# Phase turn of the convolution on TensorE, gate chain in pieces, weight casts reordered

## What was changed

The turn of v into the phase layout is made by TensorE: v is kept in one tile V, 16 matmuls with 0/1 weights (slices of `turnw`) write four PSUM banks, and ScalarE and VectorE copy two each to VP. The convolution output of main chunk 0 is turned back in the same way from SBUF to `mix`, so that its trip by DRAM falls away; the other chunks' stays, with one store for each phase. In jobs 0 to 5 of the gate chain the square is made in four pieces and the square root, the product and the scan in two; `gates` comes ahead of the next job's statistics. The casts of w_up's blocks 0 to 3 go straight to SBUF after main chunk 4's projections, and are stored to DRAM from there; of the other twelve, one each is queued in prefix jobs 1 and 2, and the rest later. Four of the eight weight folds of w_in move to GpSimd, and the loads of four of those blocks wait for the second x tile. The squares of the convolution output swap between ScalarE and GpSimd.

```diff
+        def turn_w(i, q):
+
+            return turnw[:, 96 + 128 * i - 32 * q:224 + 128 * i - 32 * q]
...
                     for d in range(SHIFTS):
                         ins = e.matmul(b[:, :n], lhsT=Wph[:, g * SHIFTS + d, :], rhs=VP[:, g, HC + o - d:HC + o - d + n], start=(d == 0), stop=(d == SHIFTS - 1))
                     ins.then_inc(p_dw, 1)
+
+            def turn(c):
+                n = full_n(c) if c < NM - 1 else full_n(c) + HALO
+                for i in range(4):
+                    b = bank("tv", c, i)
+                    if i == 0:
+                        e.wait_ge(v_glu, 4 * c + 4)
+                    for q in range(4):
+                        ins = e.matmul(b[:, :n].rearrange("p (a b) -> p a b", a=4), lhsT=turn_w(i, q), rhs=V[:, :, q:n:4], start=(q == 0), stop=(q == 3))
+                    ins.then_inc(p_tv, 1)
+
+            def turn_back():
+
+                w = MCH[0][1] // 4
+                e.wait_ge(v_yc, 16)
+                for q in range(4):
+                    b = bank("tb", q)
+                    for i in range(4):
+                        ins = e.matmul(b[:, :4 * w].rearrange("p (a b) -> p a b", a=4), lhsT=turn_w(q, i), rhs=vyS[0][:, i:16:4, 0:w], start=(i == 0), stop=(i == 3))
+                    ins.then_inc(p_tb, 1)
 
...
             conv4(0)
+            e.wait_ge(d_wg, 16)
+            gates(0)
             e.wait_ge(d_xp[1], 16)
             stat_p(1)
             xr_p(1)
-            e.wait_ge(d_wg, 16)
-            gates(0)
             for r in (1, 2):
                 conv4(r)
+                gates(r)
                 stat_p(r + 1)
                 xr_p(r + 1)
-                gates(r)
             stat_h(0)
+            e.wait_ge(v_tw, 1)
             for i in range(3):
                 r = i + EARLY
...
+                stat_h(i + 1)
+                turn(i)
                 xr_h(i)
-                stat_h(i + 1)
...
+            stat_h(4)
+            turn(3)
             ln_tiles(0, [6, 7])
             dwconv(0, range(8, 12))
...
             xr_h(4)
+            rms_c0([0, 1])
             gate_h(4)
-            rms_c0()
+            turn(4)
+            rms_c0([2, 3])
...
+            turn_back()
...
                 tables(SET_SQRT)
-                e.wait_ge(g_a2, r + 1)
-                e.activation(out=mb[:, :, :n], in_=mb[:, :, :n], func=AF.Sqrt, scale=-1.0, bias=1.0).then_inc(a_sqrt, 1)
+                k = 4 // job_parts(r)
+                for h in range(job_parts(r)):
+                    e.wait_ge(g_a2, a2_no(r, k * h + k - 1))
+                    e.activation(out=mb[:, k * h:k * h + k, :n], in_=mb[:, k * h:k * h + k, :n], func=AF.Sqrt, scale=-1.0, bias=1.0).then_inc(a_sqrt, 1)
+
+            def turn_copy(c, i):
+                w0, w = phase_cols(c)
+                e.wait_ge(p_tv, 4 * c + i + 1)
+                e.activation(out=VP[:, i:16:4, w0:w0 + w], in_=bank_of("tv", c, i)[:, :4 * w].rearrange("p (a b) -> p a b", a=4), func=AF.Copy).then_inc(a_tv, 1)
+
+            def back_copy(q):
...
                     conv_bias(r, j)
-                rstd_p(r + 1)
                 tables(SET_EXP)
                 if r == 0:
                     e.wait_ge(v_ini, 2)
                     e.wait_ge(v_sqp, 1)
                 for j in range(4):
                     gate_tanh(r, j)
+                tables(SET_LN)
                 for j in range(4):
                     exp_a(r, j)
-                if r == 1:
-                    fold_wb(4)
+                rstd_p(r + 1)
                 if r == 2:
...
 
-            def gate_b(r):
+            def gate_b(r, h):
                 n = job_n(r)
-                e.wait_ge(a_sqrt, r + 1)
+                k = 4 // job_parts(r)
+                e.wait_ge(a_sqrt, part_no(r, h))
                 e.wait_ge(v_u, r + 1)
-                e.scalar_tensor_tensor(out=ti[:, :, :n], in0=ti[:, :, :n], scalar=0.5, in1=mb[:, :, :n], op0=ALU.mult, op1=ALU.mult).then_inc(v_b, 1)
+                e.scalar_tensor_tensor(out=ti[:, k * h:k * h + k, :n], in0=ti[:, k * h:k * h + k, :n], scalar=0.5, in1=mb[:, k * h:k * h + k, :n],
+                                       op0=ALU.mult, op1=ALU.mult).then_inc(v_b, 1)
 
             scans = [0]
...
+                    e.wait_ge(p_tv, 4 * c)
                 if c == NM - 1:
                     if j == 0:
                         e.wait_ge(d_const, 64)
-                        e.tensor_scalar(out=VN[:, :, LASTM // 4:LASTM // 4 + HC], in0=dwst[:], scalar1=2.0, scalar2=None, op0=ALU.mult)
+                        e.tensor_scalar(out=V[:, :, LASTM:LASTM + HALO], in0=dwst[:], scalar1=2.0, scalar2=None, op0=ALU.mult)
...
-                for o, n, s in phase_pieces(c):
-                    ins = e.scalar_tensor_tensor(out=VN[:, 4 * j:4 * j + 4, s:s + n // 4].rearrange("p q s -> p s q"),
-                                                 in0=tg[j % 2][:, o:o + n].rearrange("p (s q) -> p s q", q=4), scalar=1.0,
-                                                 in1=b[:, o:o + n].rearrange("p (s q) -> p s q", q=4), op0=ALU.add, op1=ALU.mult)
+                for o, n, s in v_pieces(c):
+                    ins = e.scalar_tensor_tensor(out=V[:, j, s:s + n], in0=tg[j % 2][:, o:o + n], scalar=1.0, in1=b[:, o:o + n],
+                                                 op0=ALU.add, op1=ALU.mult)
                 ins.then_inc(v_glu, 1)
 
...
             xr_p(0)
-            for j in range(4):
-                conv_cast(0, j)
             for r in range(EARLY):
-                if r == 0:
-                    square_p(1)
-                    xr_p(1)
+                for j in range(4):
+                    conv_cast(r, j)
+                square_p(r + 1)
                 gate_u(r)
-                if r < 2:
-                    square_p(r + 2)
-                    fold_wb(r)
-                else:
-                    fold_wb(3)
+                xr_p(r + 1)
+                if r == 2:
                     norm_h(0)
-                gate_b(r)
-                scan(r)
-                carry(r)
-                if r < 2:
-                    for j in range(4):
-                        conv_cast(r + 1, j)
-                    xr_p(r + 2)
-                if r == 1:
-                    fold_wb(2)
...
+
                 for _ in range(k):
                     i = casts[0]
-                    if i >= 16:
-                        return
                     casts[0] += 1
-                    if i < 8:
-                        e.dma_start(out=wup_b[i], in_=wup_d[i], max_dma_last_dim=16384).then_inc(d_cu, 16)
+                    if i < 4:
+                        e.dma_start(out=wup_b[4 + i], in_=wup_d[4 + i], max_dma_last_dim=16384).then_inc(d_cu, 16)
                     else:
-                        e.dma_start(out=wdn_b[i - 8], in_=wdn_d[i - 8], max_dma_last_dim=16384).then_inc(d_cd, 16)
+                        e.dma_start(out=wdn_b[i - 4], in_=wdn_d[i - 4], max_dma_last_dim=16384).then_inc(d_cd, 16)
+
+            def cast_wu(i):
+
+                e.dma_start(out=wu[i].rearrange("p a b -> p (a b)"), in_=wup_d[i], max_dma_last_dim=16384).then_inc(d_wq[i], 16)
+
+            def fold_wb(i):
+                e.wait_ge(d_wb[i], 16)
+                e.tensor_scalar(out=w_bcd[:, :, 512 * i:512 * (i + 1)], in0=wst_b[i].rearrange("p (a b) -> p a b", a=3), scalar1=cv(CV_GMIX + i),
+                                scalar2=None, op0=ALU.mult).then_inc(g_wb, 1)
 
             def build_wph(g0, g1):
...
                     e.wait_ge(p_sh, NM)
-                e.tensor_tensor(out=mb[:, :, :n], in0=ta[:, :, :n], in1=ta[:, :, :n], op=ALU.mult).then_inc(g_a2, 1)
+                for js in ([(0, 1), (1, 2), (2, 3), (3, 4)] if r <= NP else [(0, 4)]):
+                    e.wait_ge(a_exp, 4 * r + js[1])
+                    e.tensor_tensor(out=mb[:, js[0]:js[1], :n], in0=ta[:, js[0]:js[1], :n], in1=ta[:, js[0]:js[1], :n], op=ALU.mult).then_inc(g_a2, 1)
 
             def tail_x(r):
...
+            fold_wb(0)
             square_a(0)
             tail_x(1)
             load_xp(3)
+            cast_weights(1)
+            fold_wb(4)
+            fold_wb(1)
             square_a(1)
             tail_x(2)
             load_xp(4)
+            cast_weights(1)
+            fold_wb(5)
             square_a(2)
             tail_x(3)
             build_wph(0, 4)
-            cast_weights(2)
             for i in range(3):
                 r = i + EARLY
-                build_wph(4 + 4 * i, 7 + 4 * i)
                 cast_weights(2)
+                build_wph(4 + 4 * i, 6 + 4 * i)
                 square_a(r)
-                build_wph(7 + 4 * i, 8 + 4 * i)
-                cast_weights(2)
+                build_wph(6 + 4 * i, 8 + 4 * i)
+                cast_weights(1)
                 tail_x(r + 1)
-            cast_weights(2)
+            cast_weights(1)
             ln_sub(0)
-            for b in range(4):
-                square_yc0(b)
             e.wait_ge(p_glu, 8 * NM)
             for k in range(2):
```

(135 more changed lines are left out.)

282 lines of the change are left out of this document (154 added, 128 removed).

## The program it belongs to

```python
hn = rmsnorm(x, norm_mix)
xr, gate, glu_v, glu_g = split(hn @ w_in)              # 1024 -> 4 x 512
xr_c = causal_dwconv(xr, conv_state, rnn_conv_w)       # 4 taps
r, i = sigmoid(heads(xr_c) @ w_r + b_r), sigmoid(heads(xr_c) @ w_i + b_i)
log_a = -8 * r * softplus(-lam); a = exp(log_a)
h_t = a_t * h_(t-1) + sqrt(1 - a_t^2) * i_t * xr_c_t   # RG-LRU
y_rnn = h * gelu(gate)
v = glu_v * sigmoid(glu_g)
y_conv = silu(layernorm(causal_dwconv(v, dw_state, dw_w)))   # 31 taps
x = x + concat(rmsnorm(y_rnn), rmsnorm(y_conv)) @ w_out
x = x + square(relu(rmsnorm(x) @ w_up)) @ w_down
y = rmsnorm(x, norm_final)
```

## Baseline

| what | before |
|---|---|
| measured, median of 3 runs | 1015.74 us (1013.5 to 1016.22) |
| the profiled execution's own time | 1011.49 us |
| its span on core 3 | 1009.9 us |
| span of the other cores | 994.4 to 1008.7 us |
| mean granted TensorE clock, core 3 | 0.919 |
| TensorE busy, whole span | 831.3 us (82%) |
| TensorE busy, 0 to 200 us | 18.99, 34.80, 33.21, 35.92 us in each 50 |
| TensorE busy, 200 to 500 us | 17.95, 39.49, 50.00, 33.59, 41.71, 37.15 us in each 50 |
| VectorE, ScalarE, GpSimd busy | 475.9, 424.1, 178.4 us |
| software DMA queue (casts, prefix x) | 22.51 MB, 17.7% of the 16 engines' span |
| DMA packets under 512 B | 29696 of 78146 |

### Its profile

How to read it: one execution, slowest core, us unless ns; L and a number is a source line. 1 busy time by engine, 2 the same in 40 slices (tenths; PEclk the granted TensorE clock), 3 DMA queues, 4 the chain that set the end, 5 groups by cost and what they waited for, 6 DMA issues and landing times.

```text
span 1009.9 us, 13455 instructions; the slowest of 8 cores (994.4 to 1009.9 us)
## 1 busy us (share of the span) xinstructions
PE 831.3 (82%) x4484; PEld 448.1 (44%) x4484; DVE 475.9 (47%) x647; ACT 424.1 (42%) x650; POOL 178.4 (18%) x124
## 2 busy tenths in 40 slices
PE   1676486843879958689699998999899998999995
PEld 0332143411436527355355554555455554555553
DVE  5267663833452764536432456225831357325213
ACT  2168634441536465387230562236430572314201
POOL 0111702423110440412200132001400022001100
PEclk9798697975979978798799999999999999999998
DMA  8953499995795949545925478245954379345252
GB/s 239 264 100 33 55 117 148 182 167 110 118 126 155 151 109 207 170 143 144 317 87 181 170 205 316 84 167 163 265 199 167 128 200 267 139 167 172 78 193 79
DMA packets 78146, 163.67 MB, mean 162 GB/s; under 512 B 29696, under 2 KB 62976, under 8 KB 65792
## 3 DMA queue, kind: packets, MB, share of 16 engines
q1 hardware_dynamic: 70416, 140.30, 45.9%
q0 software_dynamic: 7664, 22.51, 17.7%
HBM read 165.61 MB, written 34.25 MB: 198 GB/s over the span
## 4 chain that ended last, share of the span: by engine, by line
PE 58%; DMA 12%; DVE 10%; SPq 6%; ACT 6%; issue 5%; POOL 2%; DVEq 0%; ACTq 0%; POOLq 0%
PE ps L595 21%; PE ps L574 18%; DMA xall<-xT 6%; PE ps L380 5%; PE ps L477 5%; SPq L1451 4%; DVE ti L1009 4%; DMA xcb<-yc_spill 2%; PE ps L366 2%; SPq L1458 2%; PE ps L398 2%; DMA ti<-xT 1%; PE ps L436 1%; PE ps L417 1%; DVE ti L1003 1%
## 5 line engine op out<-in xcount | busy, mean ns | idle before, releaser
L595 PE MATMUL ps<-r 128*128 128x428 bf16 (+1 forms) x1280 | 236.6, 345 | 20.7 <-DVE r L1256 11.1
L574 PE MATMUL ps<-hn,r 128*128 128x428 bf16 (+1 forms) x1280 | 236.4, 344 | 3.6 <-ACT ta L672 3.3
L595 PEld LDWEIGHTS ps<-r 128*128 128x128 bf16 x1280 | 125.0, 98 | 129.5 <-issue 26.6
L574 PEld LDWEIGHTS ps<-hn,r 128*128 128x128 bf16 x1280 | 125.3, 98 | 109.4 <-issue 8.1
L1256 DVE TENSOR_TENSOR r<-r 128x428 bf16<-128x428 f32 (+1 forms) x120 | 81.7, 689 | 108.1 <-ACT r L913 107.9
L913 ACT ACTIVATE r<-ps 128x428 f32<-128x428 f32 (+1 forms) x160 | 81.6, 521 | 121.3 <-PE ps L574 104.3
L1415 POOL TENSOR_TENSOR r<-r 128x428 bf16<-128x428 f32 (+1 forms) x40 | 44.3, 1107 | 436.7 <-ACT r L913 436.7
L380 PE MATMUL ps<-hn,r 128*128 128x428 bf16 (+2 forms) x480 | 98.9, 364 | 15.6 <-DVE r L1053 8.8
L366 PE MATMUL ps<-xall,onesM 128*128 128x428 bf16 (+3 forms) x112 | 31.5, 442 | 60.2 <-ACT xall L644 26.3
L380 PEld LDWEIGHTS ps<-hn,r 128*128 128x128 bf16 x480 | 49.2, 103 | 60.9 <-issue 26.3
L477 PE MATMUL ps<-r 128*128 128x428 bf16 (+1 forms) x320 | 60.6, 351 | 7.6 <-POOL r L1368 7.6
(11 more groups left out here) (126 smaller groups left out, 904.9 us busy)
## 6 DMA issues: line engine op xcount, KB each, us to landing
r<-wup_b SPq DMA_DIRECT2D x40, 1024.0 KB, 7.2
r<-wdn_b SPq DMA_DIRECT2D x40, 1024.0 KB, 5.1
xall<-xT SPq DMA_DIRECT2D x8, 1712.0 KB, 20.9
wup_b<-w_up POOLq DMA_DIRECT2D x8, 1024.0 KB, 22.1
wdn_b<-w_dn POOLq DMA_DIRECT2D x8, 1024.0 KB, 17.5
r<-w_in_b SPq DMA_DIRECT2D x8, 768.0 KB, 24.8
yT<-xall SPq DMA_DIRECT2D x3, 1712.0 KB, 13.8
gg_spill<-r SPq DMA_DIRECT2D x4, 856.0 KB, 8.3
```

Of the source, the lines that this page charges most:

```text
L574: ins = e.matmul(b[:, :n], lhsT=wu[U % 4][:, k, mi * 128:(mi + 1) * 128], rhs=hn[:, k, :n], start=(k == 0), stop=(k == 7))
L595: ins = e.matmul(b[:, :n], lhsT=wd[U % 3][:, k, :], rhs=hT[:, k, :n], start=(k == 0), stop=(k == 31))
```

## On the chip

Change in run time: -0.99%.

The kernel after takes 1004.75 us (median of 4 runs, 1003.98 to 1005.51), the kernel before in the same measurement 1014.77 us: ratio 0.9901, 95% interval 0.9883 to 0.9919, so 10 us less. Forecast were 968 us, with 942 to 992 as the range.

A forecast was written before the change was run, and what follows sets the result against it. Before 500 us TensorE idles a third of the time, held by x loads, the gate chain and SyncE's queue. Gains 17 + 20 + 15 + 8 minus costs 12 make 48 us off 1015.7: 968 us, range 942 to 992.

The forecast's parts named there:

- The prefix gives 20 us, and shorter x loads 15: Prefix jobs: square in pieces, hidden product and scan 15 us, earlier gates 5; x waits of 24.34 and 39.17 us quarter shorter.
- Turns cost 18 us of TensorE, 9 on the path, and 3 for copies: Five turns and one turn back, 16 matmuls each: 18 us of TensorE, half where it idles; 3 us copies and waits.
- The 24.2 us stall for xr goes, because SyncE's queue is free: Main chunks: TensorE's stall for xr_spill, issued only after a turn's 16 small DMAs, goes; 17 us gained net.
- mix_c of chunk 0 and the first w_down give 8 us: Chunk 0's 7.6 us wait for mix_c and the first w_down's 9.6 us behind GpSimd both halve: 8 us gained.
- From 500 us on the change leaves that stretch nearly alone: After 500 us TensorE is full, and the change hardly touches that stretch; no gain or cost counted.
- The side named as strongest against, late casts of w_up: Chunk 0's w_up waits 20 us for each of the last two casts; only 30 us gained, 1026 us; slower given 0.03.

## Afterwards

### Why the prediction was right in direction and far off in size

The change gives 10 us and not 48. The main cause is that two of its own parts each cost about as much as is left: with the eight weight folds back on VectorE and ScalarE among the prefix jobs the kernel took 998.0 us, and with the five turns made by DMA as before and all else changed 997.9 and 999.5 us, where the changed kernel took 1008.6 us on the same or an equally fast chip (kernel before: 1024.0 and 1023.8 us). If the two add, which no run tried, they are 20 of the 38 us that are missing; the others are not tied to a change of their own, apart from about half of what the later chunks lost. Below, the lead is how much earlier than the kernel before a stage starts, as the mean of the eight cores.

**"The prefix gives 20 us, and shorter x loads 15."** This is the step that failed worst. Of these 35 us the start of chunk 1's projections showed 10.9, and chunk 0's started 4.3 us later than before. The forecast took GpSimd's square off the chain and put the folds of w_in that move to GpSimd, 4.2 us each, at nothing: beside them a pair of VectorE's scans takes 5.65 us in place of 2.06, and a copy of two columns 4.05 us in place of 0.17. Two more folds stood behind the third job's scans on VectorE, and TensorE waited 13.0 us for the last of them. With the folds back in place the gates of the third prefix job had a lead of 15.7 us in place of 7.4, chunk 0's projections one of 13.0 us and chunk 1's one of 20.0 us, and the whole took 10.6 us less. The cause was on record: in the kernel before, four scans took 9.41 us beside GpSimd's building of convolution weights and 4.01 us without it. One reading was wrong as well: the square is on the chain in the first two prefix jobs (3.99 and 3.92 us), not in the third. Of the loads, only the later one became shorter, and by far more than a quarter: chunk 1's took 7.0 to 10.2 us in place of 35.3 to 39.2, while the first wait for x stayed at 18.4 us (19.1 before) and the long load on the chain is now chunk 2's, 35.93 us, with TensorE idle for 16.8 us. With all casts queued later that idle time was gone, and chunk 2's projections started 21.9 us earlier; but the casts then delayed the stores of xr and gg, and the time was 1051.3 us. The Trainium skill, SBUF — State Buffer, section "SBUF: two separate sides", says that a VectorE operation with two inputs in SBUF, or in a two-port mode, and a GpSimd operation that reads SBUF lock each other out for a whole instruction; by that rule the scans beside the folds would be held, and the trace agrees: the pair of scans and the copy end within 0.03 us of the ends of GpSimd's two folds.

**"Turns cost 18 us of TensorE, 9 on the path, and 3 for copies."** A term was mis-sized. Priced by 16 matmuls that read columns side by side (3.07 us), a turn took 6.3 us, since its columns are four elements apart: 31.8 us for five. The lead fell by 16.0 us from the 4-tap convolution of chunk 0 to the second half of the 31-tap convolution, where three of the turns stand and TensorE was busy 19.3 us longer. The turns alone are not all of it: made by DMA, they left 9.4 of the 16.0 us lost there, as TensorE then idled longer behind VectorE and ScalarE. Nor was the distance a plain mistake: with v written with its phases apart the turn took 3.08 us, but one instruction of VectorE's product 1.83 us in place of 0.52, and the time was 1007.1 us. By DMA, with the same long product, the kernel was 9.9 us faster than the changed one: the turn didn't belong on TensorE.

**"The 24.2 us stall for xr goes, because SyncE's queue is free."** The stall went, and 12.8 us of lead came in that stretch, 17 were forecast. But a held queue was only part of its cause. Loading xr ahead of the turn's 16 DMAs in the kernel before gave 1.8 us, not clear of noise (1022.0 against 1023.8), and a stall of 20.1 us in place of 22.7: those 400 KB were queued at 189 us and took 47 us to land, with the DMA engines busy 98%. Two casts early alone, in the kernel before, gave a ratio of 0.9976 and a stall of 23.8 us. In the changed kernel the load was queued at 192.0 us and landed at 206.0 us; with its turns made by DMA, queued at 162.8 us, the same load took 44.5 us and landed at 207.3 us, with the DMA engines busy 97%. So the queue did not set the landing, the transfers ahead of the load did, and in the changed kernel these are done some 30 us earlier than the 236 us of the kernel before with only the order changed. What of the change brings that about wasn't run alone.

**"mix_c of chunk 0 and the first w_down give 8 us."** The first part was right and larger: the wait of 7.6 us went, and the lead grew from 7.7 to 16.8 us up to the first w_down. The second missed: the wait there rose from 9.9 to 12.9 us, and the lead fell to 12.6.

**"From 500 us on the change leaves that stretch nearly alone."** It lost another 5.6 us (12.6 to 7.0). GpSimd's copy into mix, its loops turned round, takes 4.3 us on average in place of 3.4; TensorE's gap ahead of the last four blocks that w_down reads grew from 3.4 to 4.5 us at the second and third w_down. With the copy in its old order the gap was 3.8 us and a chunk took 118.3 us, against 119.5 and the 117.3 of the kernel before. The time was then 1005.2 us against 1008.6, which alone would be within the noise.

The side named as strongest against, late casts of w_up, didn't occur: w_up of chunk 0 waited for no load. One gain has no term in the forecast: each of the 24 instructions of VectorE's product takes 0.52 us in place of 1.83. It and the doubled turn about cancel, as the 1007.1 us of the kernel without either show against 1008.6.

### What to carry to other kernels

Price a new operation by a row that has its access pattern, not only its size, and then price the other engine that would have to change the pattern. Before work moves to GpSimd, look at what VectorE does at that time. The trace before may hold the price: here four scans at 9.41 us beside GpSimd, 4.01 without. When a transfer waits in a queue and the DMA engines are 98% busy as well, a better place in the queue gives little: here the same load landed at 206 and 207 us whether it was queued at 192 or at 163 us. Ask which transfers ahead of it can be done sooner. Weight casts moved out of the way of one load can land in the way of another transfer: two stores of under 1 MB held VectorE 37.5 us and ScalarE 33.0 us here.

### What the runs showed of the hardware

- A matmul of 428 bf16 columns that lie four elements apart in SBUF took 0.560 us, of 428 side by side 0.344 us (4-tap convolution); 16 in a row took 6.26 and 3.07 us. The turn back, which reads side by side, took 0.332 us for 400. The Trainium skill, SBUF — State Buffer, section "Door 1: The DMA port swizzle", says that bf16 may be read up to 8 elements apart at no cost; here 16 matmuls at a distance of 4 took twice as long, and the measurement decides.
- VectorE's product of 428 elements, one input in PSUM, took 0.598 us read and written side by side, and 2.160 us with both inputs read and the output written in phase order (means of 12).
- One GpSimd fold of 4.2 us held a VectorE scan of 416 columns, and the next fold even a copy of two columns (4.05 us in place of 0.17), until its own end.
- 400 KB took 47.3 us from issue to landing in the kernel before with only this load moved ahead, and 44.5 us with turns by DMA, with the DMA engines 98% and 97% busy; with two casts early and the load issued at 234 us it took 3.8 us, the engines 63% busy.
- A load of x of 1.7 MB, issued at 109 us, took 7.0 to 10.2 us in the kernel after; issued at 123 us in the kernel before, with the DMA engines 97% busy, 35.3 to 39.2 us.
